# Which engine makes the low parts of the q, k and v weights in a hybrid decoder layer

## The edit

The range of slots that VectorE makes alone is dropped: even slots go to GpSimd and odd ones to VectorE throughout. GpSimd's new low parts are placed between its gating steps. On VectorE, the low part of the last output feature (`output_low(dve, KC - 1)`) moves behind that pass's weight low parts.

```diff
-LOW_BY_DVE, LOW_BY_BOTH = 5 * 8 + HL, 11 * 8 + HL
...
-        def low_engine(what, i):
-            if what == "w" and LOW_BY_DVE <= i < LOW_BY_BOTH:
-                return "dve"
-            return "dve" if i % 2 else "pool"
...
-            by = low_engine(what, i)
-            eng.wait_ge(sem(f"{what}_low_{by}"), sum(low_engine(what, k) == by for k in range(i + 1)))
+            eng.wait_ge(sem(f"{what}_low_{'dve' if i % 2 else 'pool'}"), i // 2 + 1)
...
             def lows(first, end):
-                for i in range(first, end):
-                    if low_engine("w", i) == "pool":
-                        weight_low(pool, i)
+                for i in range(first, end, 2):
+                    weight_low(pool, i)
...
-            lows(HL, LOW_BY_DVE)
+            lows(HL, KC * 6)
             pool.wait_ge(sem("scales_known"), 1)
...
             scaled_x(0)
             for c in range(TC - 1):
                 gate(c)
+                lows(KC * (6 + c), KC * (7 + c))
                 scaled_x(c + 1)
+            lows(KC * 9, KC * 10)
             gate(TC - 1)
+            lows(KC * 10, KC * 10 + HL)
             for k in range(0, KC, 2):
                 output_low(pool, k)
+            lows(KC * 10 + HL, KC * 11 + HL - 2)
...
+            lows(KC * 11 + HL - 2, KC * 11 + HL)
             pool.wait_ge(sem("wr_in"), 16 * 2)
...
@@ VectorE, passes of v
+                lows_after(n)
                 if n == N_V + 6:
                     output_low(dve, KC - 1)
-                lows_after(n)
```

More of the change, by code:

```diff
@@ L244, in slot_read @@
                 eng.wait_ge(sem("pass_done"), 4 * b + 4)
-        def low_engine(what, i):
-            if what == "w" and LOW_BY_DVE <= i < LOW_BY_BOTH:
-                return "dve"
-            return "dve" if i % 2 else "pool"
         def low_made(eng, what, i):
-            by = low_engine(what, i)
-            eng.wait_ge(sem(f"{what}_low_{by}"), sum(low_engine(what, k) == by for k in range(i + 1)))
+            eng.wait_ge(sem(f"{what}_low_{'dve' if i % 2 else 'pool'}"), i // 2 + 1)
         def low_part(eng, what, i, low, full, high):
             eng.wait_ge(sem(what + "_high"), i + 1)
-            eng.tensor_tensor(low, full, high.bitcast(F32), ALU.subtract).then_inc(sem(f"{what}_low_{low_engine(what, i)}"), 1)
+            eng.tensor_tensor(low, full, high.bitcast(F32), ALU.subtract)\
+                .then_inc(sem(f"{what}_low_{'dve' if i % 2 else 'pool'}"), 1)
         def weight_low(eng, i):
@@ L614, in _ @@
                     for i in slot_after(n, k):
-                        if low_engine("w", i) == "pool":
+                        if i % 2 == 0:
                             weight_low(pool, i)
@@ L1461, in lows_after @@
                 for i in slots_after(n):
-                    if low_engine("w", i) == "dve":
+                    if i % 2:
                         weight_low(dve, i)
```

## The program it belongs to

```python
h = rmsnorm(x, norm_mix_w)
proj = h @ w_in                       # columns: z, xbc, dt, q, k, v, f
xbc = silu(causal_dwconv(xbc)); y_ssm = rmsnorm(ssd_chunked(xs, dt, A, B, C, d_skip) * silu(z))
q, k = rmsnorm per head; y_att = rmsnorm(forgetting_attention(q, k, v, log_f))
x = x + concat([y_ssm, y_att]) @ w_out
x = x + hierarchical_moe(rmsnorm(x))  # top-1 group, top-2 of 8 experts, 32 gated MLPs
```

## Baseline

| | |
|---|---|
| median time, us | 790.08 |
| profiled execution, us (span) | 788.67 (787.0) |
| TensorE busy, us (share) | 707.7 (90%) |
| VectorE busy, us (share) | 370.4 (47%) |
| ScalarE busy, us (share) | 278.8 (35%) |
| GpSimd busy, us (share) | 144.9 (18%) |
| low parts of weights on VectorE | 84, 87.9 us, mean 1084 ns |
| low parts of weights on GpSimd | 36, 53.7 us, mean 1504 ns |

### Its profile

How to read it: one execution, slowest core, us unless ns; L and a number is a source line. 1 busy time by engine, 2 the same in 40 slices (tenths; PEclk the granted TensorE clock), 3 DMA queues, 4 the chain that set the end, 5 groups by cost and what they waited for, 6 DMA issues and landing times.

```text
span 787.0 us, 10190 instructions
## 1 busy us (share of the span) xinstructions
PE 707.7 (90%) x3774; PEld 468.6 (60%) x3774; DVE 370.4 (47%) x703; ACT 278.8 (35%) x646; POOL 144.9 (18%) x125
## 2 busy tenths in 40 slices
PE   6999999999999999899999999858999687878783
PEld 5867888788878888566566688733333232323221
DVE  6876877775877635566766533331121111202100
ACT  4934544554444455444544513202121011212100
POOL 3513332230320102001300212020212111202100
PEclk9999999999999999999999999959999898989996
DMA  8323322330312330500200099569999999999961
GB/s 274 88 100 107 105 60 64 95 107 0 107 28 81 107 105 4 213 1 2 78 31 1 16 367 419 218 267 367 397 397 399 407 409 413 402 414 403 362 201 21
DMA packets 44003, 150.25 MB, mean 191 GB/s; under 512 B 11540, under 2 KB 11632, under 8 KB 32176
## 3 DMA queue, kind: packets, MB, share of 16 engines
q1 hardware_dynamic: 38384, 134.61, 44.9%
q0 software_dynamic: 4688, 8.67, 4.5%
q10 hardware_dynamic: 880, 6.30, 2.0%
HBM read 145.09 MB, written 12.85 MB: 201 GB/s over the span
## 4 chain that ended last, share of the span: by engine, by line
PE 63%; SPq 17%; DMA 8%; DVE 6%; ACT 3%; issue 2%; POOL 0%; POOLq 0%; ACTq 0%; DVEq 0%
PE bank L1057 13%; PE bank L1059 12%; PE bank L1058 12%; SPq L354 9%; DMA s_gu<-in_w_expert_up_dram 6%; PE bank L1398 5%; SPq L370 4%; PE bank L1294 3%; SPq L364 3%; PE bank L1266 2%; PE bank L1422 2%; PE bank L1280 2%; DVE s_wl L260 2%; PE bank L1174 2%; PE bank L1270 1%
## 5 line engine op out<-in xcount | busy, mean ns | idle before, releaser
L1398 PE MATMUL bank<-s_gu,s_xgT 128*64 128x512 f32 x512 | 126.6, 651 | 37.2 <-DMA s_gu<-in_w_expert_up_dram 34.0
L1398 PEld LDWEIGHTS bank<-s_gu,s_xgT 128*64 128x64 f32 x512 | 42.6, 150 | 119.2 <-issue 113.3
L260 DVE TENSOR_TENSOR s_wl<-s_raw,s_wh 128x512 fp32r<-128x512 f32 x84 | 87.9, 1084 | 26.7 <-ACT s_wh L739 26.3
L739 ACT ACTIVATE s_wh<-s_raw 128x512 fp32r<-128x512 f32 x120 | 74.0, 630 | 42.0 <-PE bank L1059 18.4
L1057 PE MATMUL bank<-s_wh,s_hTh 128*128 128x512 f32 x192 | 78.7, 410 | 0.0
L260 POOL TENSOR_TENSOR s_wl<-s_raw,s_wh 128x512 fp32r<-128x512 f32 x36 | 53.7, 1504 | 131.5 <-ACT s_wh L739 131.0
L1059 PE MATMUL bank<-s_wh,s_hTl 128*128 128x512 f32 x192 | 75.0, 391 | 0.0
L1058 PE MATMUL bank<-s_wl,s_hTh 128*128 128x512 f32 x192 | 74.8, 390 | 0.0
L1422 PE MATMUL bank<-s_dn,s_hidT 128*64 128x512 f32 x256 | 61.2, 621 | 2.7 <-issue 2.2
L1912 DVE COPY s_hidT<-bank 128x256 f32<-128x256 f32 x16 | 6.8, 424 | 119.5 <-PE bank L1407 119.5
L988 ACT ACTIVATE s_sg<-bank,s_slot_scale 128x256 f32<-128x256 f32 x16 | 7.6, 473 | 140.5 <-PE bank L1398 140.5
(11 more groups left out here) (268 smaller groups left out, 1288.3 us busy)
## 6 DMA issues: line engine op xcount, KB each, us to landing
s_dn<-in_w_expert_down_dram SPq DMA_DIRECT2D x30, 1024.0 KB, 23.6
s_gu<-in_w_expert_gate_dram SPq DMA_DIRECT2D x28, 1024.0 KB
s_gu<-in_w_expert_up_dram SPq DMA_DIRECT2D x28, 1024.0 KB
s_raw<-in_w_in_dram SPq DMA_DIRECT2D x88, 256.0 KB, 3.6
s_raw<-in_w_out_dram SPq DMA_DIRECT2D x32, 256.0 KB, 3.7
s_xin<-in_x_dram SPq DMA_DIRECT2D x4, 512.0 KB, 5.9
s_zs<-in_x_dram SPq DMA_DIRECT2D x1, 2048.0 KB, 10.2
s_gu<-in_w_expert_gate_dram ACTq DMA_DIRECT2D x2, 1024.0 KB
```

The source lines that it names most:

```text
L260: eng.tensor_tensor(low, full, high.bitcast(F32), ALU.subtract).then_inc(sem(f"{what}_low_{low_engine(what, i)}"), 1)
L739: act.activation(wh[:, i % HL, :], raw[:, i % RAW, :], ACT.Copy).then_inc(sem("w_high"), 1)
L1398: last = pe.matmul(ps[j][r, :].rearrange("p (w f) -> p w f", w=2), m["xgT"][:, j, k, r], gu[:, half, :, k, :], start=(k == 0), stop=(k == ...
```

## Measured

Slower: a run takes 1.3% more time than it did.

The kernel after takes 800.25 us (median of 4 runs, 796.81 to 802.49), the kernel before 789.62 us (4 runs): a ratio of 1.0131, 95% interval 1.0086 to 1.0175. The profiled execution after took 800.02 us, with a span of 798.4 us.

A forecast was written before the change was run, and what follows sets the result against it. TensorE was taken to bound the stretch where the change acts. Three stalls, 5 us in all, less perhaps 0.3 us at the end of the stage, on 789.62 us before, led to a forecast of 795 us, between 789 and 801.

The forecast's parts named there:

- That a lighter VectorE buys nothing by itself: Between 225 and 270 us TensorE is busy throughout, VectorE 35.72 us; relieving VectorE gains nothing, low parts matter only if late.
- The chain from gating to stall: Behind a gating, low part 48, slot 54's refill, ScalarE's rounding and the q square come late; transposes about 6 us.
- Three equal stalls of about 1.7 us, 5 us in all: Behind the first three gatings most delay is hidden; TensorE stalls 1 to 2 us each time, 5 us in all.
- No stall at the fourth gating: The fourth gating has no fresh slots directly behind it, so the stall pattern was expected at only three gatings.
- A gain of 0.3 us at the end of the v passes: Sharing the last v low parts trims TensorE's 1.97 us idle before a score matmul by perhaps 0.3 us; loads gate it.
- The rival, that all delay is hidden: Loads land earlier, the whole delay is hidden and the late idle closes, giving 788 us; no chance of its own stated.

## Looking back

### Why the prediction was right in direction and too small in size

The main cause is program order on GpSimd. A low part of a weight is the raw weight less its rounded high part; once it is made, the raw buffer can be loaded again. The change put GpSimd's low parts directly behind the gating of each state-space chunk, though the inputs of the first in each group had been ready long before. With the same low parts moved ahead of the gating, and nothing else changed, the kernel took 787.34 us beside 787.2 us for the kernel before: a ratio of 1.0013, against 1.0131 for the change itself. Conversely, the kernel before with only three low parts moved behind the gatings took 793.45 us, a ratio of 1.0096.

- **That a lighter VectorE buys nothing by itself.** For the q, k and v passes it held within about half a microsecond: from the pass at the first gating to the last score matmul ahead of the wait in attention TensorE took 156.81 us before, and 156.26 with the low parts shared but made ahead of the gatings. It waited for nothing there in either kernel. Outside these passes it stays open: with the last slots given back to VectorE as well, the ratio to before was 0.9973.
- **The chain from gating to stall.** It held, link by link: a late low part frees its raw buffer late, the refill lands late, ScalarE's run of high parts ends late, and the square of the q tile behind it too. I had this run ending near 172.6 us; it ended at 171.44, after a start 0.84 us earlier. ScalarE's waits for raw weights rose from 1.7 to 19.7 us between 155 and 260 us.
- **Three equal stalls of about 1.7 us, 5 us in all.** This step failed in size, and is most of why 795 us became 800. The three gatings cost 0.94, 7.34 and 2.77 us, 11.05 together. I had counted only the transposes of the late tile. At the second gating TensorE waited 1.05 us for a low part, 0.79 for the transposes, and then 2.34 for the running state, which VectorE updates behind the same late tile; that update was further held up by a GpSimd product (2.36 us for a scaling that took 0.68 before). After these waits TensorE ran at half clock from 212 to 218 us: the next pass took 10.65 us to its successor instead of 9.19, and the small matmuls ahead of it 2.69 us instead of 1.46, so 2.7 us more. At this gating, waits of 4.18 us became a loss of 7.3. The refills were unequal too: from issue to ScalarE's next rounding it took 2.67, 3.94 and 2.65 us at the three gatings, where I had used 3.6 for each. Why the second took longest was not followed.
- **No stall at the fourth gating.** It held: no wait there, and the lag behind the kernel before is 10.20 us behind the third gating and 10.23 at the last score matmul ahead of the wait in attention.
- **A gain of 0.3 us at the end of the v passes.** This step had the wrong sign. TensorE's idle time before a score matmul at the start of attention grew from 1.97 to 3.08 us, and the lag behind the kernel before by 2.36 us; about half of that comes behind the wait, where the clock stays low for longer. With the low parts ahead of the gatings, giving these last slots back to VectorE, with the output low part in its old place, took the kernel from 787.34 to 783.88 us. I had let the loads alone set that point; VectorE's low parts, 1.6 us each beside GpSimd's instead of 0.6, and the output low part that now stands behind them delayed it too; which of the two weighs more was not separated.
- **The rival, that all delay is hidden.** It did not come about. Its condition was partly met, as the refills behind the first and third gating were about 1 us quicker than reckoned, but the transposes waited at all three gatings (0.51, 0.79 and 1.64 us).

The range of 789 to 801 us held the time by 0.75 us. That is the width of the range and not the sum: in the profiled executions the kernel after is 11.4 us longer, where the sum had 4.7. The sum was 6.7 us short: the gatings cost 6.05 us more than forecast and the start of attention 2.66 more; 0.85 us gained ahead of the first gating and 1.2 us that came back after the start of attention, neither of them forecast, hid part of this.

### What to carry to other kernels

Work that moves to an engine working in program order also inherits every wait that stands ahead of it: place it by the time at which its inputs are ready and its result frees a buffer, and put waiting steps with slack behind it. In this case the cost could not be read from the duration of the moved instruction (three of 1.7 us cost 0.96%), but from the buffer that it frees and from what the next engine in order must do after the refill. When several engines run behind one late tile, count all that TensorE takes from them in that pass, and the time at half clock that may follow.

### What the runs showed of the hardware

**VectorE and GpSimd take turns on some operations.** After the change, VectorE's state scaling began at 209.41 us, while a GpSimd product ran from 209.32 to 211.22, and ended at 211.77, 0.55 us after the product; alone it takes 0.68 us. The Trainium skill, page "SBUF — State Buffer", section "Who interferes with whom", says that a VectorE instruction with two SBUF inputs contends with a GpSimd instruction that reads SBUF. The same page, section "SBUF: two separate sides", says that whichever of the two starts first gets the shared ports for its whole instruction. The trace agrees with both, as the scaling reads two SBUF tensors and the product had started 0.09 us earlier. But slower instructions alone were not the loss: with the low parts ahead of the gatings the scaling still took 1.74 us, and no wait of TensorE followed.

**Small waits can cost the clock, or not.** In the kernel after, waits of TensorE of 1.05, 0.79 and 2.34 us within 6.5 us were followed by a granted clock of 0.50; waits of 1.64 and 0.85 us behind the third gating left it at 1.00. In the kernel with only three low parts moved it was the other way round: 1.00 after waits of 0.36, 0.85 and 0.66 us behind the second gating, a fall to 0.50 after 1.74 and 0.67 us behind the third. And in the kernel with the low parts ahead of the gatings and the last slots given back, a single wait of 1.43 us ahead of the score matmul, with no other idle time of TensorE from 155 us on, was followed by 0.50 in the window from 320 to 322 us. So here the length of the waits did not by itself decide it. The Trainium skill, page "TensorE: Matmul & The Clock Gate", section "What's actually happening", names two states, 2.4 and 1.2 GHz, and says that activity releases the lower one. The traces agree on the two levels: apart from windows in which the clock changes, those of 2 us show 1.00 or 0.50.
